# Eight cores: the paged K and V of a decoder step gathered in pieces of 8 KB instead of rows of 1 KB

### What is the reference?

```python
past_k = cache_sb_k[l][page_table].reshape(n_seq_s, n_pages * PAGE_SIZE, GROUP_HEADS, HEAD_DIM)
past_v = cache_sb_v[l][page_table].reshape(n_seq_s, n_pages * PAGE_SIZE, GROUP_HEADS, HEAD_DIM)
k_all = jnp.concatenate([past_k, k_h], axis=1)   # v_all alike
...
def _stick_breaking(q, k, v, q_pos0, bias):
    z = jnp.einsum('bqhd,bkhd->bhqk', q, k) * HEAD_DIM ** -0.5 + bias[None, :, None, None]
    mask = kpos[None, :] < qpos[:, None]
    log_1m = jnp.where(mask, jax.nn.log_sigmoid(-z), 0.0)
    between = lax.cumsum(log_1m, axis=3, reverse=True) - log_1m      # sum over later keys
    weights = jnp.exp(jnp.where(mask, jax.nn.log_sigmoid(z) + between, -jnp.inf))
    return jnp.einsum('bhqk,bkhd->bqhd', weights, v)
```

### What does the change do?

One indirect DMA for K and one for V replace eight each. The cache is seen as pieces of 8 rows (8 KB), and partition p takes piece p % 16 of page p // 16: it holds the eight tokens 8p to 8p+7 in order of position. The list of pages comes from the host as one number a partition. Since block j now holds the tokens 8p+j, the sum over later keys is made of other parts: all tokens of later partitions (`tri_gt` over the whole sum of a partition), the new tokens (minus ones over `d_sp` of the new block) and the tokens at and behind j in the own partition (`ident` over the running sum). The running sums are kept negative.

```diff
--- before.py
+++ after.py
@@ -394,7 +394,7 @@
         vown = take(2, 2, GW)
         gateN = take(2, 2, GW)
         used[0] = max(used[0], XS + KD * TOK)
-        page_ids, page_rows, iota = take(PAGES).bitcast(I32), take(PAGES).bitcast(I32), take(1).bitcast(I32)
+        page_ids, page_rows, iota = take(1).bitcast(I32), take(1).bitcast(I32), take(1).bitcast(I32)
         END = used[0]
         assert END <= NWORDS, END
         svN = gN
@@ -1700,7 +1700,7 @@
             z = ps[:, 6, 0:DB * 32].rearrange("p (b h t) -> p b h t", b=DB, h=H)
             if kind == "d_turn":
                 j = item[1]
-                pe.wait_ge(S("k_in"), 16 * PAGES)
+                pe.wait_ge(S("k_in"), 16)
                 pe.wait_ge(S("sb_w"), NT)
                 if j >= 2:
                     pe.wait_ge(S("d_kT"), j - 1)
@@ -1720,8 +1720,12 @@
                 ins.then_inc(S("d_z"), 1)
             elif kind == "d_e":
                 pe.wait_ge(S("d_sum"), 1)
-                pe.matmul(z[:, 0:PAGES], cc("neg_tri"), d_sp[:, 0:PAGES], start=False, stop=False, skip_group_check=True)
-                pe.matmul(z[:, 0:PAGES], cc("neg_ones"), d_sum[:, 0:PAGES], start=False, stop=True, skip_group_check=True)
+                pe.matmul(z[:, 0:PAGES], cst("tri_gt"), d_sum[:, 0].unsqueeze(1).broadcast_to([P, PAGES, H, NS]),
+                          start=False, stop=False, skip_group_check=True)
+                pe.matmul(z[:, 0:PAGES], cc("neg_ones")[0:NS, :],
+                          d_sp[0:NS, PAGES].unsqueeze(1).broadcast_to([NS, PAGES, H, NS]), start=False, stop=False,
+                          skip_group_check=True)
+                pe.matmul(z[:, 0:PAGES], ident, d_sum[:, 0:PAGES], start=False, stop=True, skip_group_check=True)
                 pe.matmul(z[0:NS, PAGES], cc("neg_tri")[0:NS, 0:NS], d_sp[0:NS, PAGES], start=False, stop=False,
                           skip_group_check=True)
                 ins = pe.matmul(z[0:NS, PAGES], ident[0:NS, 0:NS],
@@ -1730,7 +1734,7 @@
                 ins.then_inc(S("d_x"), 1)
             elif kind == "d_o":
                 pe.wait_ge(S("d_w"), 1)
-                pe.wait_ge(S("v_in"), 16 * PAGES)
+                pe.wait_ge(S("v_in"), 16)
                 pe.wait_ge(S("sb_o"), 1)
                 for j in range(DB):
                     r = P if j < PAGES else NS
@@ -1749,7 +1753,6 @@
             parts = ((slice(0, P), slice(0, PAGES)), (slice(0, NS), slice(PAGES, DB)))
             if kind == "d_z":
                 dve.wait_ge(S("sb_pv"), NT)
-                step(dve.memset(d_sp[:, PAGES], 0.0))
                 dve.wait_ge(S("d_z"), 1)
                 for r, b in parts:
                     n = b.stop - b.start
@@ -1766,9 +1769,9 @@
                 step(ins)
                 step(dve.tensor_tensor(d_sp[0:NS, PAGES], d_sp[0:NS, PAGES],
                                        cc("upper")[0:NS, 0:NS].unsqueeze(1).broadcast_to([NS, H, NS]), ALU.mult))
-                step(dve.tensor_copy(d_sum[:, PAGES - 1], d_sp[:, PAGES]))
+                step(dve.tensor_scalar(d_sum[:, PAGES - 1], d_sp[:, PAGES - 1], -1.0, None, ALU.mult))
                 for j in range(PAGES - 2, -1, -1):
-                    ins = dve.tensor_tensor(d_sum[:, j], d_sum[:, j + 1], d_sp[:, j + 1], ALU.add)
+                    ins = dve.tensor_tensor(d_sum[:, j], d_sum[:, j + 1], d_sp[:, j], ALU.subtract)
                     if j:
                         step(ins)
                 ins.then_inc(S("d_sum"), 1)
@@ -1803,16 +1806,14 @@
 
             pool.wait_ge(S("page_rows"), 1)
             for dst, src, done in ((k_page, "cache_k", "k_in"), (v_page, "cache_v", "v_in")):
-                for j in range(PAGES):
-                    pool.indirect_dma_start(dst[:, j, :], None, A[src],
-                                            bass.IndirectOffsetOnAxis(ap=page_rows[:, j:j + 1], axis=0))\
-                        .then_inc(S(done), 16)
+                pool.indirect_dma_start(dst.rearrange("p j c -> p (j c)"), None, A[src].rearrange("(n j) c -> n (j c)", j=PAGES),
+                                        bass.IndirectOffsetOnAxis(ap=page_rows, axis=0)).then_inc(S(done), 16)
 
         def page_rows_vector(dve, step):
 
             dve.wait_ge(S("pages_in"), 32)
-            step(dve.tensor_scalar(page_rows, page_ids, float(P), None, ALU.mult))
-            dve.tensor_tensor(page_rows, page_rows, iota.broadcast_to([P, PAGES]), ALU.add).then_inc(S("page_rows"), 1)
+            step(dve.tensor_scalar(page_rows, page_ids, float(P // PAGES), None, ALU.mult))
+            dve.tensor_tensor(page_rows, page_rows, iota, ALU.add).then_inc(S("page_rows"), 1)
 
 
         def others_over(eng):
@@ -1863,7 +1864,7 @@
                 sb_gpsimd(pool, item)
 
         def stage_b_sync(sp):
-            sp.dma_start(page_ids, A["pages"].partition_broadcast(P)).then_inc(S("pages_in"), 16)
+            sp.dma_start(page_ids, A["pages"]).then_inc(S("pages_in"), 16)
             sp.dma_start(iota, A["iota"]).then_inc(S("pages_in"), 16)
             for u in range(WSLOTS, len(UNITS)):
                 load_w_in(sp, u)
@@ -2156,7 +2157,7 @@
 INPUTS = (("par", (P, N_PAR), F32), ("lowrank", (P, 640), F32), ("const_a", (P, len(CONST_A), P), F32),
           ("const_c", (P, len(CONST_C), P), F32), ("xT", (D, TOK), F32), ("w_in", (D, IN_COLS), F32),
           ("w_out", (D, D), F32), ("w_up", (D, FF), F32), ("w_down", (FF, D), F32), ("states", (P, 3, GW), F32),
-          ("pages", (PAGES,), I32), ("iota", (P, 1), I32))
+          ("pages", (P, 1), I32), ("iota", (P, 1), I32))
 OUTPUTS = (("y", (P, KD, OW)), ("sk", (P, 2, OW)), ("sv", (OW, GW)), ("states", (P, 3, 2, GW)), ("shift", (P, 8, 2)))
 
 
@@ -2236,7 +2237,7 @@
     common = {"in_lowrank": lowrank, "in_const_a": const_a, "in_const_c": const_c, "in_w_in": v["w_in"][0],
               "in_w_out": v["w_out"][0], "in_w_up": v["w_up"][0], "in_w_down": v["w_down"][0],
               "in_cache_k": v["cache_sb_k"][0].reshape(n_rows, GW), "in_cache_v": v["cache_sb_v"][0].reshape(n_rows, GW),
-              "in_iota": np.arange(P, dtype=np.int32)[:, None]}
+              "in_iota": np.arange(P, dtype=np.int32)[:, None] % (P // PAGES)}
     maps = []
     for c in range(NCORES):
         xT = np.zeros((D, TOK), np.float32)
@@ -2250,7 +2251,7 @@
             states[32 * h:32 * h + 32, 1, hc] = v["state_gla"][0, c, h]
             states[r, 2, hc] = v["state_rwkv"][0, c, h].T
         maps.append(dict(common, in_xT=xT, in_par=par.copy(), in_states=states,
-                         in_pages=np.ascontiguousarray(v["page_table"][c])))
+                         in_pages=np.repeat(v["page_table"][c], P // PAGES)[:, None].astype(np.int32)))
     res = run_bass_kernel_spmd(nc, maps, core_ids=list(range(NCORES))).results
 
     def whole(name):
```

### What did one profiled run look like?

One profiled execution on the slowest core, in us unless ns is written; L12 is line 12 of the kernel. 1 busy time (PEld: TensorE's weight loads), 2 busy tenths in 40 slices (PEclk: granted clock), 3 DMA queues, 4 the chain that ended last, 5 costly groups with the idle time before them and its releaser, 6 DMA issues.

```text
span 776.4 us, 11624 instructions; the slowest of 8 cores (745.0 to 776.4 us)
## 1 busy us (share of the span) xinstructions
PE 683.5 (88%) x4998; PEld 621.5 (80%) x4998; DVE 296.5 (38%) x594; ACT 188.7 (24%) x425; POOL 73.7 (9%) x92
## 2 busy tenths in 40 slices
PE   2379999999888988895799989999989788999996
PEld 1169999889788878784687978788889788999996
DVE  1983242940240304743355273563452134110003
ACT  3423214541321311440011124343322111110001
POOL 2532120000010100017000000110000000000000
PEclk9779999989899899996699699999988579999999
DMA  8402131300400204303000000000004579999100
GB/s 241 111 1 55 41 91 46 82 0 1 109 1 1 55 1 112 127 24 107 14 2 1 1 28 1 2 1 1 1 1 162 193 225 311 314 338 375 78 1 30
DMA packets 52066, 63.75 MB, mean 82 GB/s; under 512 B 4904, under 2 KB 36144, under 8 KB 51888
## 3 DMA queue, kind: packets, MB, share of 16 engines
q1 hardware_dynamic: 50960, 60.26, 25.1%
q0 software_dynamic: 768, 2.10, 0.9%
q10 hardware_dynamic: 288, 0.66, 0.3%
HBM read 61.38 MB, written 1.63 MB: 81 GB/s over the span
## 4 chain that ended last, share of the span: by engine, by line
PE 77%; DVE 12%; DMA 4%; ACT 3%; issue 2%; another core or an unknown queue 2%; POOL 0%; SPq 0%; DVEq 0%; ACTq 0%
PE ps L590 9%; PE ps L592 9%; PE ps L591 9%; PE ps L2025 7%; PE ps L2011 7%; PE ps L1175 6%; PE ps L1190 6%; DVE buffer L517 2%; PE ps L1983 2%; PE ps L1150 2%; PE ps L1411 2%; DMA buffer<-in_xT 2%; DMA buffer<-in_w_in 2%; PE ps L722 1%
## 5 line engine op out<-in xcount | busy, mean ns | idle before, releaser
L590 PE MATMUL ps<-w_in_split,h_hi 128*128 128x256 f32 (+3 forms) x320 | 99.5, 311 | 5.3 <-DVE w_in_split L585 5.3
L591 PE MATMUL ps<-w_in_split,h_hi 128*128 128x256 f32 (+3 forms) x320 | 97.4, 304 | 0.0
L592 PE MATMUL ps<-w_in_split,h_lo 128*128 128x256 f32 (+3 forms) x320 | 97.2, 304 | 0.0
L590 PE MATMUL ps<-h_hi,w_in_split 128*128 128x344 f32 (+3 forms) x256 | 80.6, 316 | 11.0 <-DVE h_lo L539 10.6
L591 PE MATMUL ps<-h_lo,w_in_split 128*128 128x344 f32 (+3 forms) x256 | 79.7, 312 | 0.0
L592 PE MATMUL ps<-h_hi,w_in_split 128*128 128x344 f32 (+3 forms) x256 | 79.6, 312 | 0.0
L908 ACT ACTIVATE buffer<-ps 128x128 f32<-128x128 f32 (+10 forms) x111 | 35.1, 339 | 176.9 <-PE ps L592 160.0
L590 PEld LDWEIGHTS ps<-w_in_split,h_hi 128*128 128x128 f32 (+1 forms) x320 | 56.7, 177 | 9.6 <-DVE w_in_split L585 5.6
L1190 PE MATMUL ps<-buffer 128*128 128x128 f32 (+1 forms) x400 | 61.4, 293 | 1.8 <-DVE buffer L1301 1.8
L590 PEld LDWEIGHTS ps<-h_hi,w_in_split 128*128 128x128 f32 (+2 forms) x256 | 48.9, 191 | 15.5 <-issue 11.0
L1175 PE MATMUL ps<-buffer 128*128 128x128 f32 (+1 forms) x400 | 58.9, 301 | 0.7 <-DVE buffer L1288 0.3
(11 more groups left out here) (278 smaller groups left out, 955.7 us busy)
## 6 DMA issues: line engine op xcount, KB each, us to landing
buffer<-in_w_up SPq DMA_DIRECT2D x8, 2048.0 KB, 26.6
buffer<-in_w_down SPq DMA_DIRECT2D x8, 2048.0 KB, 25.4
buffer<-in_w_in SPq DMA_DIRECT2D x26, 512.0 KB, 5.0
buffer<-in_xT SPq DMA_DIRECT2D x3, 1376.0 KB, 15.1
buffer<-in_w_out SPq DMA_DIRECT2D x2, 2048.0 KB, 14.3
buffer<-in_const_c SPq DMA_DIRECT2D x1, 1408.0 KB, 6.0
buffer<-in_xT SPq DMA_DIRECT2D x1, 544.0 KB, 4.9
out_y<-buffer SPq DMA_DIRECT2D x2, 272.0 KB, 2.1
```

The source lines that it names most:

```text
L590: pe.matmul(out, a_hi, b_hi, start=first, stop=False)
L591: pe.matmul(out, a_hi, b_lo, start=False, stop=False)
L592: return pe.matmul(out, a_lo, b_hi, start=False, stop=last)
```

### What were the times without the change?

| | before |
|---|---|
| time, median of 3 | 778.38 us (776.04 to 805.15) |
| span of the profiled execution, slowest core | 776.4 us |
| spans of the 8 cores | 745.0 to 776.4 us |
| TensorE busy | 683.5 us (88%) |
| VectorE / ScalarE / GpSimd busy | 296.5 / 188.7 / 73.7 us |
| GpSimd's queue of gathers | 2.10 MB, 0.9% of the DMA engines' span |
| chain that ended last | TensorE 77%, VectorE 12%, DMA 4%, ScalarE 3%, issue 2%, another core or an unknown queue 2% |

### What did the forecast say?

TensorE was taken as the mixer stage's busy engine, with the chain mostly over it. Even chances of 778.4 + 1 - 11 = 768 us or 779 us, other cores catching part of the gain, made about 772 us, range 763 to 782 us.

### What happened to the run time?

Change in run time: -1.3%.

The changed kernel takes 766.03 us (median of 20 runs), the kernel before 778.9 us (median of 20 runs beside them). The ratio is 0.9867, with a 95% interval from 0.983 to 0.9903. Some runs of every kernel on this chip are disturbed on one die and take longer for that; the ratios, and the times given for the experiments, leave them out. The profiled execution after took 765.94 us, with a span of 764.2 us on its slowest core, again core 1.

What follows compares the result with a forecast made beforehand.

Steps and rivals of the forecast that it cites:

- a small direct cost: Score correction in the mixer stage: three TensorE products of 256 columns on the chain instead of two, about 1 us added.
- the landing of K and V is not on the path: Mixer stage: keys are wanted some 190 us after their gathers, so how fast the data lands doesn't matter.
- an unexplained 12.10 us beside the gathers: Slowest core's chain from 361.73 us, over the second half of the sixteen gathers; most of the 12 us could go.
- the engines wait for something fetched behind many small pieces: Start of mixer stage: engines wait for instructions or something else fetched behind the gathers' small pieces; most of 12 us.
- the wait belongs to the die, not to the gathers: Rival for the wait at the mixer stage's start: nothing is gained, 779 us; even chances against 768 us.
- The full gain alone: Case where the wait beside the gathers goes: 778.4 + 1 - 11 = 768 us, at even chances.
- The sum that makes 772 us: Whole kernel: even chances of 768 or 779 us, with other cores catching part of the gain, about 772 us.
- other cores would catch a part of the gain: Other cores, at most 5.3 us behind in the slowest's die (771.1 us), limit the gain, making about 772 us.
- The way to slower: Gathers at mixer start: 2 MB in one burst holds engines up 20 us instead of 12, giving 787 us.

### Why was the prediction right?

The forecast was 772 us, from 763 to 782 us, with 0.88 for a change within 2%. Measured were 766.03 us and a ratio of 0.9867 (0.983 to 0.9903). Time and class were met. One step of the way there was wrong in its mechanism, one chance was set too low, and the 772 us don't follow from their own terms.

**The main cause.** Before the change GpSimd issued sixteen gathers in a row, one each 1.2 us. While they ran, counts that TensorE raises came late on the cores of one die: on the slowest core TensorE waited 12.1 us for a count that it had raised itself. With two gathers that wait is 0, and the slowest core's span fell by 12.2 us, from 776.4 to 764.2 us (12.1 us less and the 1.1 us that the change adds make 11.0; the rest lies within what one core's span differs from run to run). With the gathers alone put back to sixteen rows of 1 KB, and the rearranged sums kept, the wait was back on four cores (11.0 to 12.8 us) and the kernel took 775.48 and 783.17 us, beside 770.32 and 771.13 us of the kernel before on the same chip. With the sixteen gathers of the kernel before left as they were but spread to one each 3.0 to 3.9 us (the second 11 to 12 us behind the first), the wait was gone too, and the time was 0.9854 of before (0.9729 to 0.9979).

**That the change has a small direct cost: right.** The prediction read two products of 256 columns on the chain, gave them a third, and said about 1 us. The stretch went from 2.38 to 3.47 us, 1.1 us more.

**That the landing of K and V is not on the path: right.** K landed 6.2 us after its one issue, V 7.6 us after; K is wanted some 190 us later and V some 220 us. Moving all gathers by about 105 us didn't delay the samples' attention either.

**That an unexplained 12.10 us beside the gathers may be theirs, and may go: right.** The prediction took it from the chain, by where it lay in time. When the sixteen gathers were moved to 454.80 us the wait moved with them, as 21.14 us of the chain from 456.51 us.

**That the engines wait for something fetched behind many small pieces: wrong.** TensorE waited for its own count, whose increment is recorded 12.10 us behind the matmuls that raise it, and in that time no instructions were loaded and no queue but that of the gathers moved anything. And the pieces don't matter: with sixteen gathers of 8 KB pieces, 16 pieces each, TensorE waited 7.9 to 13.6 us on the four cores, and with sixteen plain loads of 1 KB rows issued by SyncE no core waited at all (764.92 us in one run). The prediction came out well because "fewer pieces" and "fewer gathers" were one and the same thing in this change. For a change that cuts only the number of the pieces it would have promised some 11 us that don't come; that it was right here is luck in this step.

**The even chances for "the wait belongs to the die, not to the gathers": too low for the gain.** It was argued that the other die runs the same gathers and is 8.4 us shorter. That was a true reading, but the two causes don't exclude each other: the wait needs the dense gathers and a die in that condition. The full gain alone was put at 768 us, 2 us from the measured time.

**The sum that makes 772 us: wrong.** The mean of the two outcomes, 768 and 779 us, is 773.5 us, and other cores that catch a part of the gain would raise it, not lower it. The range, 763 to 782 us, held both outcomes, so it and "within 2%" would have been met without any gain as well; they don't bear the mechanism out.

**That other cores would catch a part of the gain: wrong, for a reason in the trace.** Core 3, 5.3 us behind, was on the same die and had the same wait (12.3 us), so it fell as well, from 771.1 to 748.8 us, by more than the wait. What caps the gain is the other die: before, its slowest core stood at

```profile
core 6: 763.2 us, clock 0.926
```

13.2 us below the slowest of all, and after the change its slowest core is at 761.4 us.

**The way to slower, that one burst of 2 MB holds up the engines for 20 us:** it didn't happen. Two issues end within 2.6 us, and TensorE's longest wait beside them is 1.5 us.

What stays open: the part between GpSimd's issue and the late counts wasn't taken apart, nor why one die has it and the other not (it was cores 0 to 3 in the runs on one chip and cores 4 to 7 in those on another). Where the counts were late, many of the gathers' increments were also missing from the record, down to 14 of 128. All runs were recorded ones, so whether the recording of the increments has a share in the wait can't be told from them.

### What carries over to other kernels?

A row of sixteen gathers from GpSimd, back to back, held up engines that have nothing to do with them: look on every core, not only on the slowest, for releases called "remote" beside DMA_INDIRECT, above all where an engine waits for its own count. Two remedies were measured and are worth about the same (0.9867 and 0.9854 of the kernel before): two gathers of longer pieces, or the same sixteen gathers 3 to 4 us apart, the second with three lines and no change of layout. The most that the removal of such a wait can give is the way down to the slowest core that doesn't have it, here 13.2 us.

### What was not expected of the hardware?

A semaphore that an engine raises and waits for itself took 12.1 us on a core of one die and 0.07 us on a core of the other, in the same program. The effect is far from proportional: with sixteen gathers in about 20 us TensorE stood 7 to 14 us in it on the four cores of a die, and moved to another place in the program they held VectorE for 21 us on the core that ended last; with eight in about 9 us it was 1.8 us on one core. 256 increments and 2 MB by SyncE's plain loads, within about 11 us, did nothing.
